# Rows of two weight blocks laid side by side in HBM, in an encoder layer on eight cores

**Profile.** One profiled execution on the slowest core, in us unless ns is written; L12 is line 12 of the kernel. 1 busy time (PEld: TensorE's weight loads), 2 busy tenths in 40 slices (PEclk: granted clock), 3 DMA queues, 4 the chain that ended last, 5 costly groups with the idle time before them and its releaser, 6 DMA issues.

```text
span 262.1 us, 3145 instructions; the slowest of 8 cores (256.8 to 262.1 us)
## 1 busy us (share of the span) xinstructions
PE 216.1 (82%) x1178; PEld 114.7 (44%) x1178; DVE 73.2 (28%) x145; ACT 58.7 (22%) x99; POOL 13.3 (5%) x24
## 2 busy tenths in 40 slices
PE   0949999999899999999999898656977776557584
PEld 0737875353797333996964232212222221111152
DVE  0476687964537100330710302010101010000101
ACT  2463725932645161010000011000000003000001
POOL 2201006300000000000100000100000000000000
PEclk9977999999999999999999979999979999999999
DMA  5999999999999999999999999999999999999931
GB/s 141 306 295 368 321 350 339 338 340 348 335 339 314 341 340 345 336 339 329 349 339 332 345 331 359 306 325 356 344 346 343 346 348 343 344 336 346 315 147 43
DMA packets 13093, 83.92 MB, mean 320 GB/s; under 512 B 1604, under 2 KB 1942, under 8 KB 3480
## 3 DMA queue, kind: packets, MB, share of 16 engines
q1 hardware_dynamic: 12792, 83.59, 94.5%
q10 hardware_dynamic: 288, 0.15, 0.2%
HBM read 83.47 MB, written 0.26 MB: 319 GB/s over the span
## 4 chain that ended last, share of the span: by engine, by line
PE 35%; SPq 34%; DMA 24%; DVE 3%; issue 2%; ACT 1%; DVEq 0%; ACTq 0%
SPq L345 33%; DMA ring<-in_stream 24%; PE bank L403 8%; PE bank L428 6%; PE bank L432 6%; PE bank L431 6%; PE bank L464 3%; PE bank L523 3%; PE bank L687 1%; PE bank L511 1%; DVE wk_lo L884 1%; ACT wk_hi L736 1%; SPq L351 1%; DVE decay L941 1%; DVE far L939 0%
## 5 line engine op out<-in xcount | busy, mean ns | idle before, releaser
L403 PE MATMUL bank<-ring,h2T 128*64 128x512 f32 x128 | 32.2, 632 | 12.9 <-DMA ring<-in_stream 12.5
L403 PE MATMUL bank<-ring,h_near 128*64 128x512 f32 x160 | 34.9, 593 | 0.0
L403 PE MATMUL bank<-ring,hidT 128*64 128x512 f32 x96 | 23.2, 605 | 12.4 <-DMA ring<-in_stream 12.4
L403 PEld LDWEIGHTS bank<-ring,h2T 128*64 128x64 f32 x128 | 8.4, 141 | 33.2 <-DMA ring<-in_stream 22.4
L403 PEld LDWEIGHTS bank<-ring,h_near 128*64 128x64 f32 x160 | 11.3, 137 | 21.8 <-issue 21.6
L403 PEld LDWEIGHTS bank<-ring,hidT 128*64 128x64 f32 x96 | 5.8, 136 | 29.2 <-DMA ring<-in_stream 22.4
L428 PE MATMUL bank<-hr_hi,wk_hi 128*128 128x512 f32 x32 | 13.8, 431 | 4.0 <-DVE wk_lo L884 4.0
L884 DVE SCALAR_TENSOR_TENSOR wk_lo<-ring,params,wk_hi 128x512 fp32r<-128x512 f32 x16 | 11.6, 750 | 11.5 <-ACT wk_hi L736 11.2
L1111 DVE TENSOR_SCALAR relu<-bank,rms 128x512 f32<-128x512 f32 x4 | 3.0, 750 | 41.5 <-PE bank L403 41.5
L736 ACT ACTIVATE wk_hi<-ring,params 128x512 fp32r<-128x512 f32 x16 | 11.1, 719 | 15.1 <-PE bank L432 8.9
L431 PE MATMUL bank<-hr_lo,wk_hi 128*128 128x512 f32 x32 | 13.4, 419 | 0.0
(11 more groups left out here) (183 smaller groups left out, 314.7 us busy)
## 6 DMA issues: line engine op xcount, KB each, us to landing
ring<-in_stream SPq DMA_DIRECT2D x75, 1024.0 KB, 30.0
x_nat<-in_x_rot SPq DMA_DIRECT2D x4, 512.0 KB, 8.2
mem_nat<-in_mem SPq DMA_DIRECT2D x2, 512.0 KB, 26.3
ring<-in_stream SPq DMA_DIRECT2D x4, 256.0 KB, 28.0
grp<-in_grp SPq DMA_DIRECT2D x1, 256.0 KB, 24.4
cos<-in_cos_table SPq DMA_DIRECT2D x1, 128.0 KB, 13.9
sin<-in_sin_table SPq DMA_DIRECT2D x1, 128.0 KB, 15.4
out<-y SPq DMA_DIRECT2D x1, 128.0 KB, 1.8
```

Of the source, the lines that this page charges most:

```text
L403: last = pe.matmul(dst[half * TOK:(half + 1) * TOK, :], lhs(k), w[:, c:c + HALF], start=k == 0, stop=k == 2 * count - 1)
```

**Timings so far.**

- median of 3 runs: 262.96 us (262.01 to 263.04)
- profiled execution, its own time: 263.9 us
- span of the slowest core (6): 262.1 us
- spans of the eight cores: 256.8 to 262.1 us
- TensorE busy: 216.1 us (82%)
- VectorE / ScalarE / GpSimd busy: 73.2 / 58.7 / 13.3 us
- moved by DMA: 83.92 MB, mean 320 GB/s

**Task.**

```python
mem_n = rms_norm(mem, mem_norm_g)
h = rms_norm(x, norm1_g[l])
proj = h @ w_in[l]                                   # 1024 x 7168
q_r, k_r, v_r, g_r, p_in, q_m, gates = jnp.split(proj, COL_SPLITS, axis=-1)
o_ret = retention_branch(q_r, k_r, v_r, g_r, ret_decay_logit[l], w_ret_o[l], pos)
o_pool = pool_branch(p_in, w_pool_grp[l], pool_scale[l], w_pool_o[l])
o_mem = memory_branch(q_m, mem_n, w_mem_kv[l], w_mem_o[l])
gate_r, gate_p, gate_m = jnp.split(jax.nn.sigmoid(gates), N_BRANCHES, axis=-1)
merged = (gate_r * o_ret + gate_p * o_pool + gate_m * o_mem).astype(x.dtype)
x = x + merged @ w_out[l]
h = rms_norm(x, norm2_g[l])
x = x + jnp.square(jax.nn.relu(h @ w_ff1[l])) @ w_ff2[l]
return rms_norm(x, final_norm_g)
```

**Patch.** The host stores the blocks in pairs. For a pair, row 0 of the first block is followed by row 0 of the second, then row 1 of each, and so on, so the rows of one block stand 16 KB apart. The DMA of block n takes every other 8 KB row of pair n // 2. The number of blocks, their order, the size of each DMA, the slots and the semaphores are as before.

```diff
-                    slot, landed = ring[SLOT_OF[n]], raw_in[SLOT_OF[n]]
+                    slot, landed, rows = ring[SLOT_OF[n]], raw_in[SLOT_OF[n]], stream[n // 2][:, n % 2, :]
                     whole = HALF if n == BLOCKS - 1 else BLOCK
-                    sp.dma_start(slot[:, 0:whole], stream[n][:, 0:whole]).then_inc(landed, 16)
+                    sp.dma_start(slot[:, 0:whole], rows[:, 0:whole]).then_inc(landed, 16)
                     for kk in range(1, BLOCK // whole):
                         c = slice(kk * whole, (kk + 1) * whole)
-                        sp.dma_start(slot[:, c], stream[n][:, c]).then_inc(tail_in[kk], 16)
+                        sp.dma_start(slot[:, c], rows[:, c]).then_inc(tail_in[kk], 16)
...
-    return np.ascontiguousarray(np.concatenate([blocks_of(parts[s]) for s in STAGES]))
+    blocks = np.concatenate([blocks_of(parts[s]) for s in STAGES])
+
+    return np.ascontiguousarray(blocks.reshape(BLOCKS // 2, 2, P, BLOCK).transpose(0, 2, 1, 3))
```

**Estimate beforehand.** The weight stream through the DMA engines was taken as the bound. 254.1 us to the last landing, plus 8 us of arithmetic and store, plus a small difference between profiled span and timed runs, gave 263.2 us, range 259.8 to 268.

**Outcome.** The kernel needs nearly the same time, 0.46% less.

The changed kernel took 261.24 us (median of 10 runs, 259.92 to 262.25), the kernel before, timed beside it, 262.19 us (10 runs, 261.90 to 263.04). The ratio is 0.9954, with a 95% interval of 0.9936 to 0.9971: a small gain of 0.95 us. Forecast was no change, 263.2 us. One later run of the kernel before, of 12, in which the cores of one die took longer at a lower granted clock, is left out of all figures.

What follows compares the result with a forecast made beforehand.

Steps and rivals of the forecast that it cites:

- The DMA engines bound the kernel: Weight stream, 79.7 of 83.9 MB moved: 16 DMA engines busy at share 1.00 from 10 to 200 us, TensorE waiting.
- no packet was added: Source rows of the weight blocks: still 8 KB for 128 partitions, so no byte, transfer or, as expected, packet is removed.
- The rate with all engines busy was expected to stay: Weight stream: change in rate put near zero, at 338 GB/s, 236 us for 79.7 MB.
- The rival that rows 16 KB apart would cost 3% of the rate: Weight reads: uneven memory channels or pages opened twice, 328 GB/s, 7 us added, 270 us; chance of slower 0.32.
- 254.1 us to the last landing stays: End of the weight stream: with the rate unchanged, the last landing was to stay at 254.1 us.
- arithmetic and store: After the last landing: about 8 us of arithmetic and the store, added to 254.1 us.
- the step from the span to the timed run: Last term of the sum: a small difference between the profiled span and the timed runs, no size stated.
- the prediction's own price: Weight stream of 236 us: one per cent of rate is 2.4 us, all of it reaching the end.
- the engines are probably spread over several blocks already: DMA reads with ten blocks in flight: engines scarcely run in one sequence even before, so rate change near zero.
- a gain if the spacing spread the reads better: Reads of the eight cores: better spread by the spacing, 1% more rate gives 260.6 us; chance of faster 0.22.

**Why the prediction was wrong.**

**The forecast was 263.2 us and no change; measured were 261.24 us against 262.19, a gain of 0.46%.** The kernel before was known at 262.96 us when the forecast was made, so it was a rise of 0.2 us that was forecast. Measured was a fall, with a ratio of 0.9954 and an interval (0.9936 to 0.9971) that leaves out no change.

**The main cause of the outcome.** The change did not make the weight stream faster; it made its parts finish more evenly, and this kernel ends with its slowest part. In the second timing of the change (12 runs against 46 of the old layout) the mean span of the eight cores went from 260.24 to 260.07 us, 0.17 ± 0.12, while the lag of the slowest core behind that mean went from 1.86 to 1.32 us, and the fastest core ended later (258.32 before, 258.87 after). The slowest core, which is the metric, gained 0.72 us; about three quarters of that are evenness among the cores.

The same is seen inside a core. A transfer adds to its semaphore 16 times, and the last of these marks of the last transfer sets the end: in seven of eight profiled executions, both of the old layout among them, every core ended 5.0 to 5.6 us after it. Averaged over the cores, this last mark came 2.6 us after the mean of the 16 marks in one execution of the old layout and 2.1 us in another, with the change 1.4 and 1.6 us. The mean mark came no earlier with the change (251.2 against 251.2 us, and 252.8 against 252.2). The last mark came 1.1 us earlier in the first pair of executions and 0.2 us later in the second, so how much of the gain in time comes from inside the cores is not settled by these profiles.

**What was right.** The DMA engines bound the kernel, and no packet was added: 12,792 packets and 83.59 MB before and after. The rate with all engines busy was expected to stay, and stayed: from 10 to 240 us each of the eight cores moved 338 to 340 GB/s before, 339 to 340 after. The rival that rows 16 KB apart would cost 3% of the rate did not come; with rows 32 KB apart the time even fell by 0.8%.

**The step that failed** is the one from rate to end: "254.1 us to the last landing stays". The prediction treated the 16 engines and the eight cores as one pipe with one rate, so that an unchanged rate meant an unchanged end. The profile before held the sign against it. Its cores ended between 256.8 and 262.1 us with the same program and the same bytes, and on the slowest the DMA share fell to 0.38 between 250 and 254 us with the stream not yet landed. A pipe that is full to the end does not look so. The unevenness of the engines and cores was missing from the sum as a term that a layout can change: about 2.6 us inside a core in that profile, and 1.9 us between the mean and the slowest core in the later runs, of which the change took 0.54 ± 0.20.

Smaller slips stand in the same sum. 254.1 us is the landing of the last block but one on the slowest core; the last piece of the stream landed there at 256.7 us, and arithmetic and store end 5.4 us after that and not 8. And the step from the span to the timed run is 1.8 us in every run, where a sum that gives 263.2 us leaves 1.1. By the prediction's own price, 1% more rate would give 260.8 us and not 260.6.

The prediction also argued that the layout does not matter because the engines are probably spread over several blocks already. The premise was not far off: a block takes 3.1 us at 338 GB/s, so the 5.3 us between the first and the last mark of a transfer late in the stream put the first and the last engine nearly two blocks apart, by this estimate. The conclusion did not follow from it.

**Gains were thought of only as rate.** The prediction granted a gain if the spacing spread the reads better, at 2.4 us for each per cent of rate. What came with the change has no counterpart in the rate that the profiles show.

**What about the new layout evens the cores is open.** Four other layouts bear on it, all with the same transfers and sizes. Contiguous blocks with one spare 8 KB row between them gave a time ratio of 0.9965, with nine spare rows 0.9945; rows 16 KB apart with a block from 38 places later between them gave 0.9959, and rows 32 KB apart 0.9924. All intervals lie below 1, while the old layout against itself gave 1.0005. So the distance of the rows is not needed (the spare rows leave it at 8 KB), nor that the next block fills the gaps, nor that a transfer's offset moves (with the block from 38 places later between the rows, each transfer begins exactly 2 MiB after the last within each half of the stream). What the five share is only that they are not blocks of exactly 1 MiB back to back. That engines which read at fixed distances of a power of two meet on the same parts of the memory would explain some of it, but no run shows which engine reads what part, and the layout with the block from 38 places later keeps such distances and still gained, so this is argued and not shown. With one spare row the cores became even and the marks inside a core, in one profile, did not (4.9 us from the first to the last mark of a transfer late in the stream, against 5.3 and 4.7 in the old layout), which that story does not explain either. With rows 32 KB apart 1.24 of the 2.01 us that the slowest core gained were in the mean of the cores, so there evenness among the cores is the smaller part; whether the rest is evenness inside the cores or rate is not shown, since the old layout has no profile on that chip. Nor was it tested whether the address at which the weight tensor begins plays a part.

The Trainium skill (DMA: Bandwidth & Descriptors, Latency and other measured facts) lists a loss for tiles whose row pitch is a large power of two, from 512 KiB on, cured by a few KiB of padding, and calls channel aliasing an inference. Pitches of 16 and 32 KB showed no loss here. Its padding is between the rows of a tile and the one here between blocks, so no run here tests its rule; its other advice, to lay tiles out contiguously, is the old layout, which was the slowest of the six.

**What to carry to other kernels.**

Where a stream of large transfers sets the end on several cores, look at how far apart the cores end and how the DMA share falls in the last microseconds before a forecast by mean rate: here the end belonged to the last DMA engine of the slowest core. Of the six layouts of the same bytes tried here the one with 1 MiB blocks back to back was the slowest. Four blocks side by side (32 KB between rows) had the lowest ratio, 0.9924 against 0.9954 and 0.9975 for two, but they were timed on different chips and the intervals of the first two overlap, so the order among the faster five is not settled. Effects of this size need many runs and the spans of all cores; a single profile overstated this one more than threefold, 3.4 us against 0.95.

**What the runs showed of the hardware that was not expected.**

- The 16 DMA engines of a core finish a transfer further apart as the stream goes on. In the old layout the 16 marks of a transfer spread over 2.8 us early and 5.3 us late (2.6 and 4.7 in a second execution); with rows 32 KB apart 2.7 and 2.9 us.
- Which core ends last changes from run to run. Over 35 runs of the old layout the mean span of each core lay between 259.7 and 260.5 us, while in a single run the cores lay 3.8 us apart on average.
- A lower granted TensorE clock did not show in the time as long as the stream was still running. On one chip all kernels ran at a mean granted clock of 0.87, the old layout included, and that one took 262.66 us there against 264.00 us on a chip where it was granted 0.97; the two chips may differ in more than the clock. With rows 32 KB apart, core 2 was granted 0.81 from 50 to 200 us and TensorE was busy for 147.5 of these 150 us; a core of the old layout at 0.98, on another chip, was busy for 137.2. (1.0 is 2.4 GHz and 0.5 is 1.2 GHz; 0.81 is a mean between these levels.) That core had 0.96 and 1.00 again in the last stretches. Where the clock stayed at about 0.8 to the end, on two cores of a second execution of the changed kernel, these ended 6.9 and 7.6 us after the last mark of the stream and not 5.0 to 5.6.
